# The loop over the two middle quads of experts, written out on three engines

### What is the reference?

```python
y = jnp.zeros_like(t)                       # t: 256 x 1024
for e in range(N_EXPERTS):                  # 16
    he = jax.nn.silu(t @ w_gate[e]) * (t @ w_up[e])      # 1024 x 512 each
    y = y + combine[:, e:e + 1] * (he @ w_down[e])       # 512 x 1024
```

### What was edited?

On TensorE, ScalarE and VectorE the loop over quads 1 and 2 becomes a Python loop, so that its body stands twice in each engine's program, with constants where the register was. This is done in all three expert stages. SyncE's loop, the conditions and loops of `more`, and the arithmetic are the same.

```diff
@@ TensorE @@
             pair(0, 0, first=True)
             pair(0, 1)
-            with pe.Fori(1, NE // 4 - 1) as q:
+            for q in range(1, NE // 4 - 1):
                 pair(q, 0)
                 pair(q, 1)
             pair(NE // 4 - 1, 0)
@@ ScalarE @@
-            with act.Fori(1, NE // 4 - 1) as q:
+            for q in range(1, NE // 4 - 1):
                 pair(q, 0)
                 pair(q, 1)
@@ VectorE @@
-            with dve.Fori(1, NE // 4 - 1) as q:
+            for q in range(1, NE // 4 - 1):
                 pair(q, 0)
                 pair(q, 1)
```

### What does the profiler show before the change?

One profiled execution on the slowest core, in us unless ns is written; L12 is line 12 of the kernel. 1 busy time (PEld: TensorE's weight loads), 2 busy tenths in 40 slices (PEclk: granted clock), 3 DMA queues, 4 the chain that ended last, 5 costly groups with the idle time before them and its releaser, 6 DMA issues.

```text
span 1480.9 us, 20887 instructions
## 1 busy us (share of the span) xinstructions
PE 1320.8 (89%) x7694; PEld 815.7 (55%) x7695; DVE 581.3 (39%) x1234; ACT 431.7 (29%) x693; POOL 410.2 (28%) x190
## 2 busy tenths in 40 slices
PE   7999987889899889998789799789997979889975
PEld 6886775534334389766234334279886853333422
DVE  5598543612112162447214222279007062322224
ACT  4554433211111146443111111145435331111110
POOL 5892643100000067151000000069964710000000
PEclk9999999999999999999899999999999999999998
DMA  7664566999999975518589999976544479999953
GB/s 285 215 201 173 186 228 231 393 402 426 426 428 428 391 283 183 190 58 338 231 344 420 426 422 428 397 269 235 191 150 191 170 321 412 422 416 420 427 221 126
DMA packets 89628, 448.04 MB, mean 303 GB/s; under 512 B 7804, under 2 KB 9768, under 8 KB 70952
## 3 DMA queue, kind: packets, MB, share of 16 engines
q1 hardware_dynamic: 85856, 445.87, 75.4%
q10 hardware_dynamic: 3656, 0.57, 0.3%
HBM read 445.38 MB, written 1.05 MB: 301 GB/s over the span
## 4 chain that ended last, share of the span: by engine, by line
PE 65%; DMA 15%; DVE 9%; issue 4%; POOL 3%; ACT 3%; ACTq 0%; SPq 0%; DVEq 0%; POOLq 0%
PE ps L419 63%; DMA ring_hi<-in_moe_w_up 10%; DMA ring_hi<-in_w_up 3%; POOL WLO L2528 3%; DMA ring_hi<-in_ada_w 1%; ACT WHI L1326 1%; DVE Z L1944 1%; DVE Z L1932 1%; DVE Z L1945 1%; DVE Z L1943 1%; DMA ring_lo<-in_w_ckv 1%; PE ps L884 1%; DMA ring_lo<-in_ret_w_in 1%; DMA ring_lo<-in_w_out 1%; POOL RS L2497 1%
## 5 line engine op out<-in xcount | busy, mean ns | idle before, releaser
L2528 POOL TENSOR_TENSOR WLO<-ring_lo,WHI 128x1024 fp32r<-128x1024 f32 (+1 forms) x154 | 379.3, 2485 | 702.6 <-ACT WHI L1326 700.7
L419 PE MATMUL ps<-ring_hi,Z 128*64 128x512 f32 x1248 | 375.4, 616 | 25.3 <-DMA ring_hi<-in_moe_w_up 14.4
L419 PE MATMUL ps<-ring_lo,Z 128*64 128x512 f32 x1152 | 350.6, 613 | 33.6 <-issue 24.3
L419 PEld LDWEIGHTS ps<-ring_lo,Z 128*64 128x64 f32 x1152 | 111.0, 141 | 248.2 <-issue 234.1
L1326 ACT ACTIVATE WHI<-ring_lo 128x1024 fp32r<-128x1024 f32 (+1 forms) x160 | 165.5, 1048 | 214.1 <-PE ps L419 177.3
L419 PEld LDWEIGHTS ps<-ring_hi,Z 128*64 128x64 f32 x1248 | 119.6, 142 | 153.7 <-issue 147.5
L2195 DVE TENSOR_TENSOR Z<-ps,Z 64x512 f32<-64x512 f32 x48 | 33.1, 689 | 357.4 <-ACT Z L1533 354.2
L1533 ACT ACTIVATE Z<-ps 64x512 f32<-64x512 f32 x48 | 28.4, 591 | 370.4 <-PE ps L419 357.6
L419 PE MATMUL ps<-WHI,HTH 128*128 128x512 f32 x320 | 126.8, 396 | 7.2 <-POOL WLO L2528 3.2
L419 PE MATMUL ps<-WLO,HTH 128*128 128x512 f32 x320 | 125.1, 391 | 0.0
L419 PE MATMUL ps<-WHI,HTL 128*128 128x512 f32 x320 | 125.1, 391 | 0.0
(11 more groups left out here) (299 smaller groups left out, 1719.2 us busy)
## 6 DMA issues: line engine op xcount, KB each, us to landing
ring_lo<-in_ada_w SPq DMA_DIRECT2D x22, 2048.0 KB, 8.1
ring_lo<-in_moe_w_gate SPq DMA_DIRECT2D x16, 2048.0 KB, 12.1
ring_lo<-in_moe_w_up SPq DMA_DIRECT2D x16, 2048.0 KB, 16.5
ring_lo<-in_moe_w_down SPq DMA_DIRECT2D x16, 2048.0 KB, 12.6
ring_hi<-in_moe_w_gate SPq DMA_DIRECT2D x16, 2048.0 KB, 13.6
ring_hi<-in_moe_w_up SPq DMA_DIRECT2D x16, 2048.0 KB, 18.5
ring_hi<-in_moe_w_down SPq DMA_DIRECT2D x16, 2048.0 KB, 16.9
ring_lo<-in_ret_w_in SPq DMA_DIRECT2D x12, 2048.0 KB, 8.1
```

The costliest lines, as they stand in the source:

```text
L419: return nc.tensor.matmul(o, l, r, start=start, stop=stop, skip_group_check=True)
L2528: nc.gpsimd.tensor_tensor(WLO[:, q, 0:size], slot(r)[:, q * size:(q + 1) * size], WHI[:, q, 0:size].bitcast(F32), ALU.subtract).then_inc(S ...
```

### How long did it take before?

| | before |
|---|---|
| median of 3 executions | 1487.97 us (1479.4 to 1488.63) |
| profiled execution: its time / its span | 1482.8 us / 1480.9 us |
| TensorE matmul busy (PE) | 1320.8 us (89%) |
| VectorE busy (DVE) | 581.3 us (39%) |
| ScalarE busy (ACT) | 431.7 us (29%) |
| read from HBM | 445.38 MB |
| chain that ended last | PE 65%, DMA 15%, DVE 9%, issue 4% |

### Did it help?

The edit hardly moved the run time (+0.48%).

The change made the kernel slower, by little but clear of the noise: 1493.74 us (median of 20 executions, 1484.91 to 1499.85) against 1486.56 us (20 executions of the kernel before, 1479.4 to 1489.85), a ratio of 1.0048 with a 95% interval of 1.0032 to 1.0063. The profiled execution took 1492.12 us, with a span of 1489.9 us, 9.0 us more than the one before.

The account below looks back on a forecast made before the run. The prediction took the weights' transfers to bound the three expert stages. About 2 us a stage gave a 6 us ceiling, of which about a third, 2 us, was kept: 1485 us, range 1476 to 1491.

Parts of the forecast that it names:

- small gain: Over the three expert stages, about 2 us kept of a 6 us ceiling, mostly from the third stage; within 1% had chance 0.88.
- Nothing is added to the executed work; only the program is longer.: In the three expert stages, writing out the loop removes register arithmetic and jumps back, and adds only program length.
- price of register arithmetic: Gap ahead of a quad's second pair, 1.62 us written out, 2.30 us in the loop: about 0.7 us in each of two rounds.
- gain of 2 us a stage from constants: Ceiling per expert stage from removing register arithmetic for the waits and one jump back; 6 us in all.
- The jump back of the loop: Ahead of the loop's second round: gap 1.06 us against 0.44 us ahead of the last quad, so about 0.6 us.
- The transfers are the limit, so TensorE's time is hidden.: In the expert stages' loops DMA engines are busy 1.01, 1.01 and 0.99; an earlier TensorE waits longer for the same transfer.
- The way to slower: Second body copy fetched while DMA is full: 1.5 us per middle pair, 18 us, about 1506 us; slower by over 1%: 0.06.

### Why the forecast of a small gain was wrong

**The main cause.** Written out, TensorE's program loses the second round of its loop, which ran with a single fetch at its start, and jumps over skipped code then wait for a fetch. In the kernel before, the twelve jumps over the extra block in the three second rounds took 0.20 to 0.22 us each, and the queue that fetches TensorE's instructions moved nothing between 408 and 472 us, in the second round of the first stage. In the written-out form the same stretch fetched five blocks of 16 KB, and four of the twelve jumps waited 2.0 to 4.7 us, 15.7 us together; TensorE's jumps over 1 us went from 7 to 11 in the whole kernel (26.1 to 39.4 us). With TensorE's loop alone written out the kernel was slower (1.0019 times as long, 1.0001 to 1.0036), with those of ScalarE and VectorE alone it was not (0.9988, 0.9966 to 1.0011). With the extra block and its jumps left out of both forms, loop and written-out form took the same time, 1425.72 and 1425.16 us. With the code of both moved by 64 instructions, other jumps became long and the written-out form was slower again, 1493.55 against 1484.86 us.

What one long jump costs shows in both directions in the third stage, measured from the condition over the extra block at the end of one pair to that of the next: behind the jump of 4.7 us at the end of the fifth pair it was 34.7 us in the kernel after, against 29.5 before; behind one of 4.1 us at the end of the third pair it was 34.7 us in the kernel before, against 28.3 after, where that jump was short. So a jump cost about 5 to 6 us there, the lower clock behind it included; in the kernel after the next pair won 1.9 us of it back.

The rival is the clock in the two stretches where an extra block runs, for there 7.9 of the 9.0 us between the two profiled executions arose. One profile of each kernel that has the extra block, in us:

| TensorE's program | span | the two stretches | the rest |
|---|---|---|---|
| loop (the kernel before) | 1480.9 | 106.6 | 1374.3 |
| loop; ScalarE and VectorE written out | 1485.9 | 114.4 | 1371.6 |
| loop, code moved by 64 instructions | 1483.0 | 114.2 | 1368.8 |
| written out (the full change) | 1489.9 | 114.4 | 1375.5 |
| written out; ScalarE and VectorE with loops | 1490.5 | 114.5 | 1376.0 |
| written out, code moved by 64 instructions | 1488.0 | 110.5 | 1377.6 |

The two stretches are long or short in either form. The rest was longer in all three written-out kernels than in all three with the loop, by 4.8 us on the mean, of 6.2 us in the spans. So the larger part of the loss lies outside the two stretches. How it divides into waiting and lower clock is not shown.

The page "Runtime: NRT & Kernel Launch" of the Trainium skill (Instruction fetch mechanics) says that code is fetched ahead in sequence in blocks of 16 KB, and that a taken branch to a target outside the held window waits for a fetch; the trace agrees, with 0.2 us against up to 4.7 us for the same instruction. The same section concludes that kernels prefer full unrolling; here the written-out form took 1.0048 times as long, and the measurement decides.

**"Nothing is added to the executed work; only the program is longer."** This is the step that failed: the forecast put the longer program at no cost. The queue of TensorE's instructions moved 93 blocks of 16 KB instead of 79, and the conditional jumps that remained now met code that was not there yet. Six more fetches alone were harmless, as the pair without the extra block shows (60 blocks against 54, no time lost); a jump that had to wait for one was not.

**The gaps were given the wrong cause.** The forecast read a gap of 2.30 us in the loop against 1.62 us in written-out code as the price of register arithmetic, 0.7 us a round. Both gaps were long jumps: the jump ahead of the first took 4402 ns, that ahead of the second 4144 ns, in the kernel before. So these gaps give no ground for a gain of 2 us a stage from constants. With the loops of ScalarE and VectorE alone written out the ratio was 0.9988 (0.9966 to 1.0011), which is no measurable gain either. The jump back of the loop, counted at 0.6 us from two gaps (1.06 and 0.44 us), is small as thought: the sequencer's own record of it was 0.21 to 0.23 us.

**"The transfers are the limit, so TensorE's time is hidden."** The forecast took the DMA shares of 0.99 to 1.01 in the loops for a bound on the whole of each stage. This held in the second stage and not in the third. By stage, TensorE's jumps over 1 us summed to the following, and the profiled execution after lost, against the one before:

| stage | long jumps before | long jumps after | lost outside the stretch with an extra block | lost in it |
|---|---|---|---|---|
| first | 11.2 us (3) | 10.7 us (3) | 0 | none runs |
| second | 4.3 us (1) | 13.2 us (4) | 0.2 us | 4.1 us |
| third | 10.7 us (3) | 15.5 us (4) | 2.0 us | 3.8 us |

In the second stage 8.9 us more of jumps cost 0.2 us; the chain that ended last goes through five waits for a transfer there, of 17 to 23 us each, so a TensorE that comes late can wait less. In the third stage 4.8 us more of jumps cost 2.0 us. There the chain of the kernel before still had two waits for a transfer (start us, us, what):

```profile
1347.62 17.27 DMA ring_hi<-in_moe_w_up
...
1372.81 22.01 DMA ring_hi<-in_moe_w_up
```

In the kernel after none is left between 1217 us and the end: the chain goes from one computing engine to the next, most of it TensorE, so that a late TensorE was no longer covered.

**The clock.** It is a term that the forecast left out. A long jump is an idle gap for TensorE, and the granted clock could fall behind it: after the one at 1358 us, 3.43 us idle, it was 0.50 (1.2 GHz) from 1362 to 1368 us, and 32 matmuls took 9.85 us where the next 32 took 7.05. In the stretch from 1330 to 1390 us the granted clock was 1.00 before and 0.89 after. It does not follow the long jumps alone: in the two stretches with an extra block, without a long jump, it was 0.97 and 0.93 before and 0.88 and 0.88 after, and 0.88 and 0.88 too with ScalarE and VectorE alone written out, a kernel that was not slower. Over the timed executions the mean granted clock was 0.959 (20 of the kernel after) against 0.963 (41 of the kernel before), 0.961 with TensorE alone written out, and 0.973 in both forms without the extra block. An estimate from these means: 0.004 of 1488 us is about 6 us of clock for the full change, which lost 7.2 us, and 0.002 of it about 3 us with TensorE alone, which lost 2.6 us. The sum of the long jumps does not order the two so (39.4 and 40.8 us). This is a likeness of sizes and no proof: a slower clock can follow from longer waits, and no run here isolates its share of the loss.

**The way to slower.** The one that the forecast named, a second copy of the body that has to be fetched while the DMA engines are full, at 1.5 us for each of twelve middle pairs, was the right kind. Its price was wrong: of the twelve jumps in the second rounds four waited, in part under the waits for transfers, and the loss was 7.2 us and not 18 us.

**What stays open.** No run kept the jumps over the skipped blocks without the two blocks that ran, or held the clock; so the share of waiting and the share of clock are not separated. With TensorE alone written out the ratio was 1.0019 (1.0001 to 1.0036), with all three engines 1.0048 (1.0032 to 1.0063), at nearly the same pattern of jumps. Whether the other two engines add to the loss once TensorE is slower was not tried. Nor does the sum of the long jumps give the time to the microsecond: it rose by 13.3 us for a loss of 7.2 us in the full change, and by 4.8 us for a difference of 8.7 us between the two moved kernels.

### What carries over to other kernels?

Before a loop is written out, look at how its rounds get their instructions: here the body of two pairs cost one fetch at the start of its second round and none after, and the jumps inside it were short. Where the written-out code keeps conditional blocks that are mostly skipped, each skip can run past what has been fetched; ask the trace for the duration of the branch instructions of the busiest engine, one by one, and for the packets of its instruction queue, before a gap called "issue" is put down to register arithmetic. If code must be written out, a straight line without such blocks lost nothing here. And before the difference of two profiles is shared out among causes, look whether stretches that the change left alone differ as well: here two of them, at a lower clock, held 7.9 of 9.0 us, and another kernel with the loop in TensorE's program, its code only moved, had them just as long.

### What did the runs show of the hardware?

The same conditional jump of TensorE took 0.2 to 0.6 us in most cases and 2.6 to 5.7 us where a packet of TensorE's instruction queue began while it lasted: in the profiles of the six kernels that have the condition, all 42 of over 2.5 us hold such a packet, and 2 of the 246 shorter ones do (14 of these took 0.6 to 2.2 us). Which jumps are long depends in part on where the code lies: after a shift by 64 instructions the five jumps expected to be long by their place took 4.2 to 4.6 us, and the six expected to be partly long 0.4 to 4.6 us.

A loop body of two pairs, with four skipped blocks in it, ran its second round nearly without a fetch: in the kernel before q8 moved one block in the whole second round of a stage, at its start (at 406.9, 849.4 and 1333.1 us), and none after it, where the written-out kernels moved four or five. ScalarE and VectorE passed the same conditions in under 0.1 us each time, in both forms.
